# Moving the sums of hidden rows from VectorE to GpSimd in a two-level feed-forward kernel

### What does this kernel compute?

```python
def _swiglu(x, w_gate, w_up, w_down):
    return (jax.nn.silu(x @ w_gate) * (x @ w_up)) @ w_down

x = _layernorm(ALPHA * x + 0.5 * _swiglu(x, ffa_w_gate, ffa_w_up, ffa_w_down), ln1_g, ln1_b)   # (1088, 1024), d_ff 2816
# ... token mixer, ln2 ...
x = _layernorm(ALPHA * x + 0.5 * _swiglu(x, ffb_w_gate, ffb_w_up, ffb_w_down), ln3_g, ln3_b)
```

### Which lines change?

The four sums of each pair move from VectorE's list (two in each of the first two slots of the next even unit) to GpSimd's, where they stand before the differences of block u in even unit u, and thus behind those of block u - 1. The differences of block e move from turn e + 1 to turn e of GpSimd's list. ScalarE sends the sums, and makes the first SiLU of a pair, one slot earlier in its list (index 2 instead of 3). The token copy leaves the last unit and stands behind the units; the last pair's sums are sent directly behind its hidden blocks. SyncE queues the first weights of the second part later against the hidden blocks. At the end VectorE takes the statistics of the right halves of the last four rows ahead of the last sums, and GpSimd drops a wait for the last split hidden block.

```diff
--- before.py
+++ after.py
@@ -552,7 +552,7 @@
                 load_h(k)
             loaded = 4
             for s in range(DSLOTS):
-                while loaded < WSLOTS // 2 and down_slot_of(2 * loaded) <= s + (4 if 2 * loaded < 2 * NE else 7):
+                while loaded < WSLOTS // 2 and down_slot_of(2 * loaded) <= s + (1 if 2 * loaded < 2 * NE else 7):
                     load_w(2 * UNITS + loaded)
                     loaded += 1
                 if s + HR < DSLOTS:
@@ -843,9 +843,9 @@
                         silu(e, 3)
                     if i == 0 and g == 0 and e >= 1:
                         send_hidden(e - 1)
-                    if i == 3 and g == 0 and e >= 1:
+                    if i == 2 and g == 0 and e >= 1:
                         send_sums(e - 1)
-                    if g == 0 and i == 3:
+                    if g == 0 and i == 2:
                         silu(e, 0)
                     if g == 0 and i == 5:
                         silu(e, 1)
@@ -854,16 +854,14 @@
                     if u == UNITS - 1 and i in (2, 3, 6):
                         h_hi(2 * min(i - 2, 2))
                         h_hi(2 * min(i - 2, 2) + 1)
-                    if u == UNITS - 1 and i == 5:
-                        token_hi(0)
                     fill(7 * u + i + WC)
+            token_hi(0)
             h_hi(6)
             h_hi(7)
             send_hidden(NE - 1)
+            send_sums(NE - 1)
             k = WC
             for t in range(DSLOTS - HC):
-                if t == 2:
-                    send_sums(NE - 1)
                 while k < WSLOTS and down_slot_of(k - WC) == t:
                     fill(UP + k)
                     k += 1
@@ -979,21 +977,6 @@
                 dve.wait_ge(Q.silu_made.h, Q.silu_made.at(4 * e + 1))
                 V.tensor_tensor(halves(SG[:, 0, :]), halves(SG[:, 0, :]), pair_bank(0), ALU.mult).then_inc(Q.h_made.h, 1)
 
-            def hidden_sums(e, part):
-
-                if e >= 1 and part == 0:
-                    dve.wait_ge(Q.hs_out.h, Q.hs_out.at(48 * e))
-                q = [SG[:, j, :512] for j in range(4)]
-                if part == 0:
-                    dve.wait_ge(Q.h_made.h, Q.h_made.at(4 * e + 4))
-                    V.tensor_tensor(s1, q[1], q[3], ALU.add).then_inc(Q.hs_made.h, 1)
-                    dve.wait_ge(Q.hs_made.h, Q.hs_made.at(4 * e + 1))
-                    V.tensor_tensor(s2, s1, q[0], ALU.subtract).then_inc(Q.hs_made.h, 1)
-                else:
-                    V.tensor_tensor(q[1], q[0], q[1], ALU.subtract).then_inc(Q.hs_made.h, 1)
-                    dve.wait_ge(Q.hs_made.h, Q.hs_made.at(4 * e + 2))
-                    V.tensor_tensor(s4, q[2], s2, ALU.subtract).then_inc(Q.hs_made.h, 1)
-
             def h_lo(s):
                 dve.wait_ge(Q.hhi_made.h, Q.hhi_made.at(s + 1))
                 V.tensor_tensor(hidden(s, 1), hidden_raw(s), hidden(s, 0).bitcast(F32), ALU.subtract).then_inc(Q.hlo_made.h, 1)
@@ -1099,11 +1082,8 @@
                     if u == UNITS - 1 and i in (2, 3, 6):
                         h_lo(2 * min(i - 2, 2))
                         h_lo(2 * min(i - 2, 2) + 1)
-                    if u == UNITS - 1 and i == 5:
-                        token_lo(0)
                     fill(7 * u + i + WC)
-                    if i < 2 and g == 0 and e >= 1:
-                        hidden_sums(e - 1, i)
+            token_lo(0)
             h_lo(6)
             h_lo(7)
             k = WC
@@ -1112,8 +1092,6 @@
                     fill(UP + k)
                     k += 1
                 h_lo(t + HC)
-                if t < 2:
-                    hidden_sums(NE - 1, t)
                 if t == 7:
                     token_lo(1)
                 if t == 9:
@@ -1150,11 +1128,12 @@
                 if t == 6 * NE - 1:
                     for a in range(4):
                         take("u3", a)
+            for p in range(5, NT):
+                half_stats(p, 1)
             for a in range(4):
                 p = 5 + a
                 take("c21", a)
                 half_stats(p, 0)
-                half_stats(p, 1)
                 variance(p)
                 if a >= 1:
                     left(p - 1)
@@ -1174,6 +1153,19 @@
                     if k >= 1:
                         pool.wait_ge(Q.d_made.h, Q.d_made.at(4 * e + k))
                     G_.tensor_tensor(hraw[:, out, :512], hraw[:, a, :512], hraw[:, b, :512], ALU.subtract).then_inc(Q.d_made.h, 1)
+
+            def hidden_sums(e):
+
+                if e >= 1:
+                    pool.wait_ge(Q.hs_out.h, Q.hs_out.at(48 * e))
+                q = [SG[:, j, :512] for j in range(4)]
+                pool.wait_ge(Q.h_made.h, Q.h_made.at(4 * e + 4))
+                G_.tensor_tensor(s1, q[1], q[3], ALU.add).then_inc(Q.hs_made.h, 1)
+                pool.wait_ge(Q.hs_made.h, Q.hs_made.at(4 * e + 1))
+                G_.tensor_tensor(s2, s1, q[0], ALU.subtract).then_inc(Q.hs_made.h, 1)
+                G_.tensor_tensor(q[1], q[0], q[1], ALU.subtract).then_inc(Q.hs_made.h, 1)
+                pool.wait_ge(Q.hs_made.h, Q.hs_made.at(4 * e + 2))
+                G_.tensor_tensor(s4, q[2], s2, ALU.subtract).then_inc(Q.hs_made.h, 1)
 
             def add_sum(t, dh, a):
                 z = z_half(t, dh)
@@ -1187,8 +1179,11 @@
                         Q.slo_made.h, 1)
             pool.wait_ge(Q.slo_made.h, Q.slo_made.at(4 * 5))
             for u in range(UNITS):
-                if 1 <= u <= NE:
-                    differences(u - 1)
+                if u >= 2 and u % 2 == 0:
+                    hidden_sums(u // 2 - 1)
+                if u < NE:
+                    differences(u)
+            hidden_sums(NE - 1)
             for a in range(4):
                 wait_taken(pool, "u2", a)
                 pool.wait_ge(Q.res_scaled.h, Q.res_scaled.at(2 + a))
@@ -1204,7 +1199,6 @@
             pool.wait_ge(Q.gb_in.h, Q.gb_in.at(32))
             for p in range(5):
                 right(p)
-            pool.wait_ge(Q.hlo_made.h, Q.hlo_made.at(DSLOTS))
             for a in range(4):
                 wait_taken(pool, "u3", a)
                 pool.wait_ge(Q.res_scaled.h, Q.res_scaled.at(6 + a))
```

### What did one profiled run look like?

One profiled execution on the slowest core, in us unless ns is written; L12 is line 12 of the kernel. 1 busy time (PEld: TensorE's weight loads), 2 busy tenths in 40 slices (PEclk: granted clock), 3 DMA queues, 4 the chain that ended last, 5 costly groups with the idle time before them and its releaser, 6 DMA issues.

```text
span 2482.2 us, 52856 instructions
## 1 busy us (share of the span) xinstructions
PE 2376.9 (96%) x21174; PEld 2104.4 (85%) x21174; DVE 1567.3 (63%) x2730; ACT 1020.0 (41%) x1786; POOL 434.6 (18%) x421
## 2 busy tenths in 40 slices
PE   7999999999989999999999999999799999999996
PEld 7999999988877799666656888877799999998885
DVE  6777766665674747767633444463777766666576
ACT  5333333353534747433322333331533333345443
POOL 4222100000052212000000032333522310000005
PEclk9999999999999999999999999999899999999998
DMA  4565523396536444422113012243355542339652
GB/s 157 171 202 170 201 75 109 131 317 213 181 115 177 130 118 126 122 64 61 35 46 126 26 56 68 86 162 136 127 197 200 181 169 91 121 129 317 201 187 84
DMA packets 306656, 346.57 MB, mean 140 GB/s; under 512 B 39634, under 2 KB 206371, under 8 KB 304883
## 3 DMA queue, kind: packets, MB, share of 16 engines
q1 hardware_dynamic: 252946, 286.85, 35.8%
q10 hardware_dynamic: 52256, 53.62, 6.3%
q0 software_dynamic: 1216, 2.80, 0.4%
HBM read 244.25 MB, written 98.41 MB: 138 GB/s over the span
## 4 chain that ended last, share of the span: by engine, by line
PE 84%; DVE 8%; ACT 4%; issue 3%; DMA 1%; POOL 0%; ACTq 0%; SPq 0%; POOLq 0%; DVEq 0%
PE ps_b L626 18%; PE ps_a L626 17%; PE ps_a L639 8%; PE ps_b L639 8%; PE ps_rk L3006 6%; PE ps_pj L1478 4%; PE ps_wo L3801 3%; PE ps_mp L2194 3%; PE ps_mp L2220 2%; PE ps_pj L1460 1%; PE ps_mp L2208 1%; PE ps_mp L2179 1%; PE ps_rk L3096 1%; PE ps_rk L3002 1%; PE ps_b L679 1%
## 5 line engine op out<-in xcount | busy, mean ns | idle before, releaser
L626 PE MATMUL ps_a<-X_a,W_a 128*128 128x272 f32 x3696 | 466.6, 289 | 6.4 <-DVE X_a L913 3.9
L626 PEld LDWEIGHTS ps_a<-X_a,W_a 128*128 128x128 f32 x3696 | 464.8, 189 | 8.2 <-DVE X_a L913 4.2
L626 PE MATMUL ps_b<-X_b,W_b 128*128 128x272 f32 x3696 | 465.7, 289 | 4.8 <-DVE X_b L913 3.9
L626 PEld LDWEIGHTS ps_b<-X_b,W_b 128*128 128x128 f32 x3696 | 464.6, 189 | 5.9 <-DVE X_b L913 4.1
L639 PE MATMUL ps_a<-W_a,H_a 128*128 128x512 f32 x924 | 217.0, 392 | 5.7 <-DVE H_a L999 5.7
L639 PE MATMUL ps_b<-W_b,H_b 128*128 128x512 f32 x924 | 216.7, 392 | 5.7 <-DVE H_b L999 5.7
L639 PEld LDWEIGHTS ps_a<-W_a,H_a 128*128 128x128 f32 x924 | 174.9, 190 | 42.6 <-DVE W_a L952 6.1
L639 PEld LDWEIGHTS ps_b<-W_b,H_b 128*128 128x128 f32 x924 | 174.7, 189 | 42.5 <-DVE W_b L952 6.1
L724 ACT ACTIVATE W_a<-wraw_a 128x512 fp32r<-128x512 f32 x154 | 95.9, 629 | 165.8 <-PE ps_a L626 65.7
L724 ACT ACTIVATE W_b<-wraw_b 128x512 fp32r<-128x512 f32 x154 | 95.8, 629 | 165.0 <-PE ps_b L626 64.3
L952 DVE TENSOR_TENSOR W_b<-wraw_b,W_b 128x512 fp32r<-128x512 f32 x154 | 112.4, 736 | 72.2 <-ACT W_b L724 71.9
(11 more groups left out here) (495 smaller groups left out, 4298.5 us busy)
## 6 DMA issues: line engine op xcount, KB each, us to landing
hraw_a<-hidden SPq DMA_DIRECT2D x77, 256.0 KB, 3.7
hraw_b<-hidden SPq DMA_DIRECT2D x77, 256.0 KB, 3.7
wraw_pj<-in_w_in SPq DMA_DIRECT2D x28, 512.0 KB, 4.0
wraw_a<-in_ffa_w_gate SPq DMA_DIRECT2D x22, 512.0 KB, 4.7
wraw_a<-in_ffa_w_up SPq DMA_DIRECT2D x22, 512.0 KB, 4.8
hraw_a<-in_ffa_w_down SPq DMA_DIRECT2D x22, 512.0 KB, 5.5
down_sums<-hraw_a SPq DMA_DIRECT2D x11, 1024.0 KB, 6.3
wraw_a<-down_sums SPq DMA_DIRECT2D x44, 256.0 KB, 2.9
```

The lines of the kernel that those rows point to most:

```text
L626: last = nc.tensor.matmul(ps[:, bank + p, :PIECE], W[:, n % WC, wp, k * P:(k + 1) * P], operand(i, xp)[:, k, p * PIECE:(p + 1) * PIECE], s ...
```

### How fast was the old version?

| quantity | value |
|---|---|
| median of 3 runs | 2483.45 us (2478.12 to 2483.91) |
| the profiled execution's own time, and its span | 2483.91 us, 2482.2 us |
| TensorE matmul (PE) busy | 2376.9 us, 96% of the span |
| VectorE (DVE) busy | 1567.3 us, 63% |
| ScalarE (ACT) busy | 1020.0 us, 41% |
| GpSimd (POOL) busy | 434.6 us, 18% |
| the chain that ended last | PE 84%, DVE 8%, ACT 4%, issue 3%, DMA 1% |

### Did it help?

Change in run time: +5.9%.

The changed kernel takes 2628.73 us (median of 4 runs, 2625.25 to 2635.40) against 2483.68 us before (median of 4): a ratio of 1.0592, with a 95% interval of 1.0563 to 1.0621. That is 145 us slower.

A forecast was written before the change was run, and what follows sets the result against it. The prediction took TensorE to set the pace in the FFNs' first parts. Stalls 115, restarts 20 and later loads and token copy 3, less gains of 7, made 131 us more: 2612 us, range 2565 to 2645.

The forecast's parts named there:

- Who stalls, where and how often: First parts: TensorE lacks the snapshot, late behind GpSimd's differences and sums, in units 2, 4, 6, 8 and 10 of each FFN.
- The length of a stall: TensorE's sixth slot in those units: the snapshot comes 11 to 13 us late; ten times 11.5 us, or 115 us.
- The clock: TensorE after each stall: idling lowers its clock, so 2 us are added for each restart, 20 us in all.
- The gains: First parts: VectorE's relief gives back 5 us; the earlier statistics give about 2 us at the two ends.
- the term of 3 us for the later weight loads and token copy: Later weight loads and token copy: they were claimed to add 3 us to the time.
- The other way out that the prediction named: First parts: sums early enough or wait hidden by buffers, only VectorE's relief counts; about 2474 us, chance of faster 0.04.

### Why was the prediction right in its main step and short in a small one?

The main cause of the measured 145 us is the place of the four sums in GpSimd's list. They stand behind the differences of a weight block that SyncE fetches only within the same unit, when the differences before it have been stored and their buffer is free. So for ten of the 22 pairs (five in each FFN, as long as any of its eleven blocks are left) they are late; ScalarE waits for them ahead of a PSUM snapshot, and TensorE waits for the snapshot, 100.4 us in ten waits. With nothing but the sums put ahead of the differences, the kernel took 2514.98 us against 2628.73 us, and the ten waits were gone: 116.5 of the 145.0 us, each kernel counted from the before of its own session (2486.48 and 2483.68 us).

- Who stalls, where and how often. The prediction named GpSimd's order as the cause, the snapshot as what TensorE lacks, and units 2, 4, 6, 8 and 10 of each FFN. The trace has just ten such waits. Moving only the send and the first SiLU back behind the snapshot gained only 13 us (2618.23 us): the waits stayed, ten of them and 85.4 us, with VectorE as the releaser: its combination stands behind a split whose weight copy ScalarE makes only after the send.
- The length of a stall. Forecast were 11 to 13 us, with 11.5 in the sum; the mean is 10.0 us (100.4 / 10). GpSimd was quicker than in the trace of before: with VectorE itself stopped, the differences took 5.33 us in place of 6.41, and a sum 1.26 us.
- The clock. Forecast were 20 us for ten restarts. The granted clock fell from 1.00 to 0.50, the lower of its two levels, in the stall of unit 6 of the first FFN, and the first parts' matmul time grew from 466.6 + 465.7 to 474.0 + 477.0 us, by 18.7 us. The forecast had a row for the low clock (0.59), but its 2 us for a restart were worked out from none: that the size fits is partly luck.
- The gains. Forecast were 7 us, 5 from VectorE's relief and 2 at the end. TensorE's waits for VectorE's combinations in the first parts fell from 3.2 us (2.3 + 0.9) to none, and the end got 0.7 us shorter: about 4 us. In the two kernels where the last statistics were put back behind the last sums, the end was as long as before. TensorE's one wait at the start of each first part differs between runs whose code is the same there (2.7 to 5.8 us in the second FFN), and is not counted.
- The step that failed is the term of 3 us for the later weight loads and token copy, which left out GpSimd's dropped wait. The smaller parts cost 27 us: with the token copy, GpSimd's wait and the order of the last statistics put back, and nothing else, the kernel took 2604.23 us. By the trace it is, in each FFN, 5.3 us of waiting for the token copy, 1 to 3 us more matmul time behind it, and 6 us more wait for the last hidden blocks (11.7 against 5.7 us). The prediction did not mention the dropped wait; by the trace it was what kept GpSimd's sums from slowing VectorE's last splits from 0.69 to 1.74 us each. No run parted the token copy from the dropped wait, so their shares stand by the trace alone; the later weight loads stayed in every run, and cost nothing that can be seen in the kernel that came back to the time of before (2489.87 us against 2486.48).
- The other way out that the prediction named: the sums come early enough, or buffers hide the wait, and only VectorE's relief counts (2474 us). With the sums ahead of the differences, so that they did come early, and the smaller parts undone, the kernel took 2489.87 us, a ratio of 1.0008 (0.9992 to 1.0024): to within about 4 us nothing was lost, and nothing gained. TensorE had waited only 3.2 us for VectorE's combinations before, and here it waited 5.6. Beside GpSimd, VectorE's own instructions got longer: its busy time rose to 1606.9 us, from 1567.3 before, with 88 fewer instructions.

Forecast were 2612 us, and 2628.73 us lies within 2565 to 2645. The terms, 131 us in all, give 2614 on top of 2483.45, so a slip of 2 us stands in the forecast itself (and in the 2474, where 7 us of gains give 2476). The errors (15 us too much for the stalls, 1 for the clock, 24 too little for the smaller parts, 3 too much for the gains, and 4.5 us in the mixer that nothing explains) partly cancel, so how close the total came is in part luck.

### What carries over to other kernels?

Before moving work to an idle engine, look at what stands ahead of it in that engine's list and when that can start: a list runs in order, and an item behind a late transfer is as late as the transfer, however idle the engine is on average. Then ask who waits for the moved result, and whether that wait stands ahead of something urgent in its own list. A wait that seems to be needless may be keeping two engines out of each other's way, so time the neighbours beside each other before dropping it.

### What did the runs show of the hardware?

A VectorE tensor_tensor on 128 x 512 elements with both inputs in SBUF took 0.69 us alone and 1.74 us while GpSimd ran its own tensor_tensor; GpSimd's took 1.26 us alone and 1.60 to 1.74 us beside VectorE. The prediction had not priced this. The Trainium skill's page "SBUF — State Buffer", section "Who interferes with whom", says that a VectorE instruction with two SBUF inputs contends with a GpSimd instruction that reads SBUF. The trace agrees, with 0.69 against 1.74 us. In the changed kernel, just ahead of the splits that took 1.74 us, VectorE ran additions that read one input from PSUM beside GpSimd's first sums, and there neither was slowed: 0.68 us for an addition, 1.27 us for a sum.
